# RWKV recurrence: chunks of 128 tokens worked as two halves of 64, with 64x64 tiles and no joined inverse

**Profiler page.** How to read it: one execution, slowest core, us unless ns; L and a number is a source line. 1 busy time by engine, 2 the same in 40 slices (tenths; PEclk the granted TensorE clock), 3 DMA queues, 4 the chain that set the end, 5 groups by cost and what they waited for, 6 DMA issues and landing times. The chain is left out here.

```text
span 4455.5 us, 81172 instructions
## 1 busy us (share of the span) xinstructions
PE 3875.2 (87%) x34104; PEld 2555.2 (57%) x34104; DVE 1641.3 (37%) x3904; ACT 981.8 (22%) x2310; POOL 220.7 (5%) x226
## 2 busy tenths in 40 slices
PE   5887879999879969999868788799998899599998
PEld 2664547777778833444336655577777787244443
DVE  1454544555532241111124545455554322411111
ACT  2222323333321110000032223233333211100000
POOL 0001100000000000111100011000000000011110
PEclk8998879999989979999989888899999899799999
DMA  6401000000032148999862000000000321489997
GB/s 240 153 4 35 32 19 19 17 18 3 3 107 71 64 165 309 395 393 398 309 250 108 6 33 33 33 5 17 19 2 3 113 66 64 168 338 392 397 396 302
DMA packets 86966, 612.49 MB, mean 137 GB/s; under 512 B 14132, under 2 KB 26420, under 8 KB 52292
## 3 DMA queue, kind: packets, MB, share of 16 engines
q1 hardware_dynamic: 74308, 584.15, 33.5%
q0 software_dynamic: 12288, 23.07, 2.4%
HBM read 581.46 MB, written 30.97 MB: 137 GB/s over the span
## 5 line engine op out<-in xcount | busy, mean ns | idle before, releaser
L2559 PE MATMUL ps<-expert_w,expert_xT 128*64 128x512 f32 x2048 | 458.0, 600 | 3.5 <-DVE expert_xT L2648 3.3
L2559 PEld LDWEIGHTS ps<-expert_w,expert_xT 128*64 128x64 f32 x2048 | 142.3, 138 | 288.9 <-issue 283.7
L1314 PE MATMUL ps<-merge_h_high,merge_w_high 128*128 128x320 f32 x768 | 261.4, 340 | 19.9 <-DVE merge_h_low L1378 19.9
L1007 PE MATMUL ps<-w_da,hT 128*128 128x384 f32 x640 | 229.1, 511 | 16.5 <-PEq L129 13.1
L1315 PE MATMUL ps<-merge_h_low,merge_w_high 128*128 128x320 f32 x768 | 239.3, 312 | 0.0
L1316 PE MATMUL ps<-merge_h_high,merge_w_low 128*128 128x320 f32 x768 | 238.9, 311 | 0.0
L2564 PE MATMUL ps<-expert_w,expert_xT 128*32 128x256 f32 x4096 | 234.3, 380 | 0.0
L2559 PE MATMUL ps<-expert_w,expert_hT_l 128*64 128x512 f32 x1024 | 226.8, 595 | 0.5 <-ACT expert_hT_l L2633 0.5
L1321 PE MATMUL ps<-yT,merge_w 128*128 128x320 f32 x768 | 222.1, 432 | 0.0
L1632 PE MATMUL ps<-hT,w_rw 128*128 128x320 f32 x640 | 211.6, 458 | 1.2 <-ACT rw_vt L1976 0.7
L2564 PEld LDWEIGHTS ps<-expert_w,expert_xT 128*32 128x32 f32 x4096 | 126.5, 110 | 128.8 <-issue 51.9
(11 more groups left out here) (433 smaller groups left out, 7006.9 us busy)
## 6 DMA issues: line engine op xcount, KB each, us to landing
expert_w<-in_w_expert SPq DMA_DIRECT2D x192, 2048.0 KB, 18.3
w_mod_ring<-in_w_mod SPq DMA_DIRECT2D x32, 1024.0 KB, 7.1
merge_w<-in_w_merge SPq DMA_DIRECT2D x48, 512.0 KB, 3.8
w_mod_first<-in_w_mod SPq DMA_DIRECT2D x8, 2048.0 KB, 13.5
w_ml<-in_w_ml SPq DMA_DIRECT2D x6, 2048.0 KB, 7.9
w_da<-in_w_da SPq DMA_DIRECT2D x8, 1536.0 KB, 6.8
w_rw<-in_w_rw SPq DMA_DIRECT2D x8, 1536.0 KB, 6.7
merge_w<-in_w_merge SPq DMA_DIRECT2D x48, 256.0 KB, 4.1
```

The costliest lines, as they stand in the source:

```text
L1007: m = nc.tensor.matmul(g.ps[:, bank_of(h, t), 0:3 * P], g.hT[:, k, tile(t)], w[:, k, :], start=k == 0, stop=k == KB - 1)
L1314: nc.tensor.matmul(bank, high[:, k], xh, start=q == 0 and k == 0, stop=False)
L2559: m = mm(g.ps[64 * n:64 * n + 64, bank, :], lhs, w[:, j, kk, 512 * n:512 * n + 512], start=first, stop=last)
```

**Old kernel.**

| | us |
|---|---|
| median of 3 runs | 4470.12 |
| lowest, highest | 4458.2, 4472.35 |
| profiled execution, its own time | 4457.38 |
| its span in the trace | 4455.5 |
| TensorE (PE) busy in the span | 3875.2 (87%) |
| VectorE (DVE) busy | 1641.3 (37%) |
| ScalarE (ACT) busy | 981.8 (22%) |

**Computes.**

```python
def rwkv_scan(S0, r, w, kk, kka, kt, v):
    def step(S, inp):
        r_t, w_t, kk_t, kka_t, k_t, v_t = inp
        sk = jnp.einsum('bhvk,bhk->bhv', S, kk_t)
        S = S * w_t[:, :, None, :] - sk[..., None] * kka_t[:, :, None, :] + v_t[..., None] * k_t[:, :, None, :]
        return S, jnp.einsum('bhvk,bhk->bhv', S, r_t)

    xs = tuple(jnp.moveaxis(a, 1, 0) for a in (r, w, kk, kka, kt, v))
    S, ys = lax.scan(step, S0, xs)
    return jnp.moveaxis(ys, 0, 1), S
```

**Patch.** A 128-token chunk is still prepared whole, but it is solved as two halves of 64 tokens in turn, each with its own right side, solve and increment, and the state in the middle kept in `S0[:, 2]`. The 128-wide products of pairs and of the state become 64x64 tiles (or 128 rows by 64 columns), `corners`, `halfway`, `edges` and the zeroed 128x128 F go, and the last update makes only the half of the inverse that is used. In the inverse's start, an identity matmul over 512 columns that put `first` into PSUM, for two products to be added to it, goes; VectorE adds the identity to the second power instead, and the products alone give the result. Some buffers move or get one more copy (`ar` three, `vt` two), the triangular masks become 64 wide, so masking reads half as many columns, and copies on ScalarE follow the new shapes. The diff below is cut to the inverse, the solve and their order.

```diff
                 def pair_b(c, d):
                     pe.wait_ge(st.ac_masked, c + 1)
-                    for j in range(2):
-                        m = mm(g.ps[:, 3 + j, d * 2 * P:(d + 1) * 2 * P], bk[hh[j], d, 1, :], ar[hh[j], c % 2, d].rearrange("p q t -> p (q t)"), start=True, stop=True)
+                    for j, B in tiles64:
+                        to = g.ps[hh[B], 3 + j, d * P:(d + 1) * P].rearrange("p (q t) -> p q t", q=2)
+                        m = mm(to, bk[hh[j], d, 1, hh[B]], ar[hh[j], c % 3, d, :, hh[B]], start=True, stop=True)
                     if d:
...
-                def corners(c, part):
-                    if part == 0:
-                        pe.wait_ge(st.tok_taken, c + 1)
-                    else:
-                        pe.wait_ge(st.corner_half, c + 1)
-                    for j in range(2):
-                        d = part if j == 0 else 1 - part
-                        m = mm(g.ps[hh[d], 6, j * RN:(j + 1) * RN], bk[hh[j], d, 0, hh[d]], ar[hh[j], c % 2, d, 0, hh[1 - d]], start=True, stop=True)
...
                 def start_inverse(c):
                     pe.wait_ge(st.near_ready, c + 1)
-                    if c:
-                        pe.wait_ge(st.f_ready, 2 * c)
                     for j, d, B in both_blocks:
                         low, high = near[hh[B], j, 1 - d, d], near[hh[B], j, d, d]
                         for slot, lhs, right in ((1 - d, high, low), (d, low, high)):
                             o = (4 * j + of(slot, d)) * RN
                             m = mm(g.ps[hh[B], 2, o:o + RN], lhs, right, start=True, stop=True)
                     m.then_inc(st.sq2_ready, 1)
+
+                def third_power(c):
+                    pe.wait_ge(st.sq2_taken, c + 1)
+                    for j, d, B in both_blocks:
+                        o = (2 * j + d) * RN
+                        m = mm(g.ps[hh[B], 2, o:o + RN], near2[hh[B], j, d, d], near2[hh[B], j, 1 - d, d], start=True, stop=True)
+                    m.then_inc(st.sq4_ready, 1)
                     pe.wait_ge(st.first_ready, c + 1)
                     if c:
                         pe.wait_ge(st.x_taken, XT * c)
-                    mm(g.ps[:, 1, :], g.c["ident"], flat(first[:]), start=True, stop=False)
-
-                def third_power(c):
-                    pe.wait_ge(st.sq2_taken, c + 1)
-                    for i, (j, d, B) in enumerate(both_blocks):
-                        low2, high2 = near2[hh[B], j, 1 - d, d], near2[hh[B], j, d, d]
-                        mm(to_x(j, 1 - d, d, B), first[hh[B], j, d, d], low2, start=False, stop=False)
-                        mm(to_x(j, d, d, B), low2, first[hh[B], j, d, d], start=False, stop=i >= 6)
-                        o = (2 * j + d) * RN
-                        m = mm(g.ps[hh[B], 2, o:o + RN], high2, low2, start=True, stop=True)
-                    m.then_inc(st.sq4_ready, 1)
-
-                def grow(of_y):
+                    pe.wait_ge(st.sq2_eye_ready, c + 1)
+                    for j, d, B in both_blocks:
+                        low2_eye = near2_eye[hh[B], j, 1 - d]
+                        mm(to_x(j, 1 - d, d, B), first[hh[B], j, d, d], low2_eye, start=True, stop=True)
+                        m = mm(to_x(j, d, d, B), low2_eye, first[hh[B], j, d, d], start=True, stop=True)
+                    m.then_inc(st.third_ready, 1)
+
+                def grow(of_y, last=False):
                     for j, d, B in both_blocks:
                         yy = of_y(j, d, B)
-                        mm(to_x(j, 1 - d, d, B), x_upper(j, d, B), yy, start=True, stop=True)
-                        m = mm(to_x(j, d, d, B), yy, x_upper(j, d, B), start=True, stop=True)
+                        if not last or d:
+                            m = mm(to_x(j, 1 - d, d, B), x_upper(j, d, B), yy, start=True, stop=True)
+                        if not last or not d:
+                            m = mm(to_x(j, d, d, B), yy, x_upper(j, d, B), start=True, stop=True)
                     m.then_inc(st.upd_ready, 1)
...
-                def halfway(c):
-                    pe.wait_ge(st.corner_taken, c + 1)
-                    pe.wait_ge(st.x_taken, x_count(c, NL, 1))
-                    for j in range(2):
-                        for d in range(2):
-                            m = mm(g.ps[hh[1 - d], 2, j * RN:(j + 1) * RN], corner[hh[d], c % 2, j], XX[hh[d], j, 1, d], start=True, stop=True)
-                    m.then_inc(st.half_ready, 1)
-
...
-                def edges(c):
-                    pe.wait_ge(st.half_taken, c + 1)
-                    pe.wait_ge(st.x_taken, XT * (c + 1))
-                    for j in range(2):
-                        for d in range(2):
-                            B = 1 - d
-                            m = mm(g.ps[hh[d], 2, P + j * RN:P + (j + 1) * RN], half_way[hh[B], j], F[hh[B], j, d, hh[B]], start=True, stop=True)
-                    m.then_inc(st.edge_ready, 1)
...
-                def right_side(c):
-                    if c % NC:
-                        pe.wait_ge(st.scaled, c - c // NC)
+                    grow(lambda j, d, B: Y[hh[B], i, 2 * j + d], i == NL - 1)
+
+                def right_side(c, part):
+                    state = S0[:, 2] if part else S0[:, c % 2]
+                    if part:
+                        pe.wait_ge(st.mid_ready, c + 1)
+                    elif c % NC:
+                        pe.wait_ge(st.scaled, scaled_count(c))
                     else:
                         for i in (VT, VT + 1):
                             pe.wait_ge(side_taken[i % 2], before(c // NC, i) + 1)
-                    pe.wait_ge(st.bd_masked, c + 1)
-                    if c:
-                        pe.wait_ge(st.out_taken, 2 * c)
+                    if not part:
+                        pe.wait_ge(st.bd_masked, c + 1)
+                        if c:
+                            pe.wait_ge(st.out_taken, 2 * c)
+                    alone = not part and c % NC == 0
+                    if not alone:
+                        for d in range(2):
+                            mm(g.ps[turn(part, d), 5, 0:P], ar[:, c % 3, d, 0, turn(part, d)], state[:, d], start=True, stop=False)
+                    for d in (part, 1 - part)[::-1]:
+                        B = turn(part, d)
+                        for j in range(2):
+                            m = mm(g.ps[B, 5, j * RN:(j + 1) * RN], bd[B, c % 2, j, d, 0], vt[B, c // NC % 2, tiles(c)[d], hh[j]], start=alone, stop=alone or j == 1)
+                    m.then_inc(st.rhs_ready, 1)
+
+                def solve(c, part):
+                    if not part:
+                        pe.wait_ge(st.x_taken, XT * (c + 1))
+                    pe.wait_ge(st.rhs_taken, 2 * c + part + 1)
+                    for j in range(2):
+                        for d in range(2):
+                            B = turn(part, d)
+                            m = mm(g.ps[B, 5, (2 + j) * RN:(3 + j) * RN], F[B, j, d], rhs[B, part, j], start=True, stop=True)
+                    m.then_inc(st.sk_ready, 1)
+
+                def increment(c, part):
+                    if part and c % NC == NC - 1:
+                        return
+                    pe.wait_ge(st.sk_taken, 2 * c + part + 1)
+                    if not part:
+                        pe.wait_ge(st.tok_taken, min(c + 2, M))
+                    for q in (1, 0):
+                        for j in range(2):
+                            for d in range(2):
+                                B = turn(part, d)
+                                right = vt[B, c // NC % 2, tiles(c)[d], hh[j]] if q else sk[B, part, j]
+                                m = mm(g.ps[hh[j], 5 + d, 0:RN], bkt[B, c % 2, d, q, hh[j]], right, start=q == 1, stop=q == 0)
+                    m.then_inc(st.inc_ready, 1)
+
+                def output(c):
+                    h, n = c // NC, c % NC
+                    if n == 0:
+                        pe.wait_ge(st.state_ready, h + 1)
+                    elif n < NC - 1:
+                        pe.wait_ge(st.scaled, scaled_count(c + 1))
+                    else:
+                        pe.wait_ge(st.sk_taken, 2 * c + 2)
                     for d in range(2):
-                        if c % NC:
-                            mm(g.ps[:, 5, d * P:(d + 1) * P], ar[:, c % 2, d, 0, :], S0[:, c % 2, d, :], start=True, stop=False)
-                        for j in range(2):
-                            o = d * P + j * RN
-                            m = mm(g.ps[:, 5, o:o + RN], bd[:, c % 2, j, d, 0], vt[:, tiles(c)[d], hh[j]], start=c % NC == 0, stop=c % NC == 0 or j == 1)
-                    m.then_inc(st.rhs_ready, 1)
-
-                def solve(c):
-                    pe.wait_ge(st.f_ready, 2 * (c + 1))
-                    pe.wait_ge(st.rhs_taken, c + 1)
-                    for q in range(4):
-                        d, j = q // 2, q % 2
```

(179 more changed lines are left out.)

119 lines of the change are left out of this document (55 added, 64 removed).

**Predicted.** TensorE was taken to pace the recurrence, so removed matmul work comes off nearly whole: about 165 us taken away, 5 and 15 us put back, net about 145 us less, giving 4325 us, range 4245 to 4395.

**Outcome.** Run time went down by 4.2%.

| | before | after |
|---|---|---|
| median, us | 4464.16 | 4272.69 |
| lowest, highest, us | 4442.49, 4472.35 | 4264.02, 4278.05 |
| ratio | | 0.958, 95% interval 0.9555 to 0.9604 |
| TensorE busy in the trace, us | 3875.2 | 3680.5 |
| span less TensorE busy, us | 580.3 | 595.6 |

The account below looks back on a forecast made before the run.

Parts of the forecast that it names:

- The smaller products: Increment, solve and output: more small tiles against fewer wide products, taken as roughly even, say 5 us of cost.
- The second step in turn: Recurrence: second right side, solve and state update bring hand-offs, mostly covered by next chunk's inverse; 0.4 us a chunk, 15 us.
- The way to the other side: ScalarE and VectorE chain uncovered: five to six 0.7 us gaps a chunk, near 4485 us; chance of slower 0.04.
- The joining: Halfway, edges and corners of the inverse: removal saves about 28 us real matmul time and 34 us of hand-off gaps.
- The third power's products: Inverse: products adding onto the wide result cost 98 against 68 ns; 58 us listed, perhaps 30 real, saved.
- The identity matmul: Inverse's start: removing it saves its 52.5 us of busy time over 40 chunks, with nothing beside it.
- The half of the last update: Inverse's last update: dropping half its products saves about 44 us of listed time, some 22 us real.

**Why the prediction was right in its direction, and where its sum was wrong.**

**What the gain is.** The kernel got 191 us faster (4464.16 to 4272.69 us) because TensorE, which sets the pace of the recurrence, has less work there: its busy time fell by 194.7 us, its idle time rose by 15.3. Most of the gain is work taken away: the joining of the two diagonal blocks, the identity matmul and half of the last update together gave 132 us. Another 69 us came from cutting wide products down to the two 64x64 blocks on their diagonal. 4325 us had been forecast, 145 us less than the 4470.12 known then, with a range of 4245 to 4395. That removed matmul work comes off the end nearly whole was right, and the time lies in the range; but the sum is short by 46 us, because several of its terms were wrong and partly made up for each other.

**The smaller products were the term that failed.** The forecast took more 64x64 tiles in place of fewer wide products as even, 5 us of cost, and left the pairs, which shrink too, out of its sum. The kernel before without its joining (the block that couples the halves left out of the inverse), without the identity matmul and with half of the last update took 4333.74 us; with the pairs, masks, right side, solve and output also cut to the two diagonal blocks in 64x64 tiles it took 4264.74 us. So this is a gain of 69 us, the part of the outcome that the forecast lacked. At full clock a chunk's output takes 1.56 us instead of 2.28, and eight solve instructions of 64x64 take 0.32 us, start to next start, where eight of 128x128 take 0.93; the pairs' two wide lines fell from 39.4 and 47.1 us of busy time to 27.0 and 31.3. The forecast counted instructions and not blocks. Two of the four blocks of each wide product are left out, one that is zero and one that couples the halves. The gain seems to lie there, though no kernel with all four blocks in tiles was run: an estimate from the full update, 32 instructions of 64x64 in 1.13 us, says that a solve with all four blocks in tiles would have taken longer than the wide 0.93. The 69 us were measured in a kernel that leaves the coupling out; the kernel as changed does it through the middle state.

**The second step in turn.** 15 us of exposed hand-offs were forecast. The kernel as changed, with its two halves in turn, is 8 us slower than the one with the same tiles in a single step (4272.69 against 4264.74), and TensorE is idle 12 us longer (595.6 against 583.2). This difference is near the noise, and the kernel in a single step leaves out the products that couple the halves, so 8 us is the price of both and no exact one. The smaller products had themselves brought 19 us of idle time, perhaps because less work is left to cover the hand-offs. The way to the other side, five to six exposed gaps a chunk, did not come: the new chain lies between the steps of the next chunk's inverse. It shows only in single waits, such as 10.1 us of TensorE's for the new state in most of layer 1.

**The joining.** 28 us of matmuls and 34 of gaps were forecast; taken out alone it gave 76 us (4465.46 to 4389.81), with 44.9 us less busy and 22 less idle time. The mechanism was right, the matmuls were undersized and the gaps oversized. The forecast gave all three groups of these products 18.4 us of listed time; the one that makes the corner block has 25.5.

**The third power's products.** 30 us had been put on their adding onto what stands in PSUM. With the same products overwriting instead, and the identity's part so left out of the result, the kernel took 4460.53 us against 4465.46 (ratio 0.9983, 0.9968 to 0.9998): adding costs 5 to 8 us, at most some 14. The forecast had read 98 ns apiece for these products against 68 for those of an update. That was a misreading of the listed busy time, in which each of several interleaved lines lists nearly its whole block: a third power with the fourth is a block of 48 instructions (62.9 us over 40), an update one of 32 (131.3 us over 120), 33 and 34 ns an instruction. The fourth power's products, which run between them and add onto nothing, are listed with 61.0 us, and this could be seen in the profile before.

**The identity matmul.** 52 us were forecast, its busy time. Taken out of the kernel before and its addition given to VectorE, it gave 8 us (ratio 0.9983, 0.997 to 0.9996; 10 by the medians); put back into the changed kernel it cost 32 us (4304.26 against 4272.69). At full clock it takes 0.96 us, 38 over 40 chunks; the 52.5 of the group include executions at half clock. What was missing in the forecast is the clock. Taken out alone, the granted clock of the recurrence in the traces was 0.90 and 0.91 instead of 0.95 and 0.93, and TensorE stayed as busy as before. The timed runs bear this out, with a mean clock of the whole kernel of 0.919 to 0.922 in ten against 0.924 to 0.932 in nineteen. In the kernel that also has no joining and half of the last update the identity matmul is missing too, and its clock was 0.928 to 0.933. What in the lone removal pulled the clock down stays open; it also put the third power's products in another order and behind an addition on VectorE.

**The half of the last update.** 22 us were forecast. It was not run alone. With the identity's part it gave 56 us beyond the kernel without joining (4389.81 to 4333.74), which leaves room for both terms near their size, but doesn't divide them.

Together: taking away gave 132 us (forecast 166, if the terms are added), the tiles 69 (forecast a loss of 5), the second step cost 8 (forecast 15). 132 + 69 - 8 = 193. These are steps from one measured kernel to the next, so that their sum meets the 191 us is no test of them. In the kernels of this count the blocks that couple the halves are left out, so the division between smaller products and second step holds for these kernels; the parts of the first 132 are not additive, as the identity's 8 and 32 us show.

**What to carry to other kernels.**

Where TensorE sets the pace, price small fp32 products by the start-to-start time of their block in the timeline, at a place where the granted clock is 1.00; sums of busy time by group count the time of interleaved lines more than once and mix both clocks. Here a wide product of a triangular matrix was worth cutting down to the 64x64 blocks on its diagonal although a serial step was added, with other work between the hand-offs; count the blocks that the cut leaves out, and not the instructions. Read the granted clock of the stage beside every ablation: here a matmul taken out came back as slower matmuls in one kernel, and in another it did not.

**What the runs showed of the hardware that was not expected.**

- Removing 40 matmuls of 0.96 us from the recurrence, their addition given to VectorE, left TensorE's busy time unchanged: 557.86 us instead of 555.16 in layer 1, with the granted clock down from 0.95 to 0.90. At the same place, after a like idle stretch near 969 us (2.02 and 2.03 us), one kernel ran on at 1.00 and the other at 0.53. The whole kernel's mean clock was lower in every one of its ten timed runs (0.919 to 0.922) than in any of nineteen of the kernel before (0.924 to 0.932). With the joining and half of the last update taken out as well, it was 0.928 to 0.933 without the same matmuls. So the fall goes with this one kernel and not with the missing matmul alone, and its cause stays open. The Trainium skill (TensorE: Matmul & The Clock Gate, Part 1) says that how long matmuls stay slow varies from run to run of one kernel; the 0.924 to 0.932 of the kernel before agree.
- Products that add onto a wide result in PSUM cost next to nothing more than products that overwrite it: 0.9983 (0.9968 to 0.9998) of the time when all sixteen of each chunk were changed to overwrite.
- At full clock, from their start to the next instruction's start, eight instructions of 128x128 by 64 columns took 0.93 us, eight of 64x64 by 64 columns 0.32, and a block of 32 of the latter 1.13 us.
